# Expert blocks reordered: narrow and wide alternate from the second block on, and two wide blocks in a row stand near the end

### Which function is being tuned?

```python
top_val, top_idx = lax.top_k(logits, 4)            # 512 tokens, 32 experts
top_w = softmax(top_val)
def expert_block(e, xb):
    gu = xb @ w_gate_up[e] + b_gate_up[e]          # 1024 -> 2048, gate and up interleaved
    hid = gate * sigmoid(1.702 * gate) * (up + 1)  # gate, up clamped at 7
    return hid @ w_down[e] + b_down[e]             # 1024 -> 1024
out = h + segment_sum(expert_block rows * top_w)   # added per token
```

### What does the change do?

The places of the wide blocks become 0, 2, 4, ..., 28 and 29. Block 1 is narrow now and block 29 wide; 16 are wide as before. The routing part, which turned an expert's rank into its place with four operations on columns, now picks it from a small table that GpSimd fills early. The hardware loop over pairs of steps starts at step 3 instead of 5 (12 passes, as before), with two steps written out before it and four behind it.

```diff
-N_WIDE = 16
+WIDE = tuple(range(0, 29, 2)) + (29,)
+N_WIDE = len(WIDE)
-PAIRS = 12
+LOOP_FIRST, LOOP_STEPS, LOOPS = 3, 2, 12
+STATIC_BEFORE, STATIC_AFTER = range(1, LOOP_FIRST), range(LOOP_FIRST + LOOP_STEPS * LOOPS, 31)
...
         def wide(b):
 
-            return b <= 2 or (b < 29 and b % 2 == 0)
+            return b in WIDE
...
@@ -535,6 +554,9 @@
             step(nc.gpsimd.iota(tiec[:], pattern=[[1, 1]], base=0, channel_multiplier=-1,
                                 allow_small_or_imprecise_dtypes=True))
             step(nc.gpsimd.memset(tiec[0:1, :], SKIP))
+            for rank, n, place, apart in PLACE_RUNS:
+                step(nc.gpsimd.iota(places[:, rank:rank + n], pattern=[[apart, n]], base=place, channel_multiplier=0,
+                                    allow_small_or_imprecise_dtypes=True))
...
@@ -1116,11 +1138,8 @@
                                            op1=ALU.add).then_inc(first_ready, 1)
 
             link(nc.vector.tensor_scalar(sm[:], rank[:], float(N_WIDE), None, ALU.is_ge))
-            nc.vector.tensor_scalar(sgn[:], sm[:], -2.0, 1.0, ALU.mult, ALU.add)
-            link(nc.vector.scalar_tensor_tensor(out=side[:], in0=sm[:], scalar=-27.0, in1=rank[:], op0=ALU.mult, op1=ALU.add))
-            link(nc.vector.scalar_tensor_tensor(out=side[:], in0=side[:], scalar=2.0, in1=sgn[:], op0=ALU.subtract, op1=ALU.mult))
-            link(nc.vector.scalar_tensor_tensor(out=side[:], in0=side[:], scalar=0.0, in1=sgn[:], op0=ALU.max, op1=ALU.mult))
-            nc.vector.tensor_tensor(pos[:], side[:], rank[:], ALU.add)
+            link(nc.vector.scalar_tensor_tensor(out=gt[:], in0=iota_e[0:E, 0:E], scalar=rank[:, 0:1], in1=places[:], op0=ALU.is_equal, op1=ALU.mult))
+            nc.vector.tensor_reduce(pos[:], gt[:], AX_X, ALU.add)
...
@@ -1218,7 +1237,8 @@
 
             lows(static_step(1), (0, 1))
             gate_up(0, True)
-            tokens_low(1)
+            if wide(1):
+                tokens_low(1)
             hidden(0, True)
             lows(static_step(1), (2,))
...
-            for s in (1, 2, 3, 4):
+            for s in STATIC_BEFORE:
                 block_step(static_step(s))
-            with pe.Fori(0, PAIRS) as i:
-                for step in loop_pair(i):
+            with pe.Fori(0, LOOPS) as i:
+                for step in loop_steps(i):
                     block_step(step)
-            for s in (29, 30):
+            for s in STATIC_AFTER:
                 block_step(static_step(s))
```

More of the change, by code:

```diff
@@ L44, with place_runs @@
 ROUND = 12582912.0
-IDENT, DIST, ROUTE_CONSTS, LATE_CONSTS = 2, 4, 18, 27
+IDENT, DIST = 2, 4
 CONSTS = 16 * (3 + GROUPS + 1)
-PAIRS = 12
+LOOP_FIRST, LOOP_STEPS, LOOPS = 3, 2, 12
+STATIC_BEFORE, STATIC_AFTER = range(1, LOOP_FIRST), range(LOOP_FIRST + LOOP_STEPS * LOOPS, 31)
 PACKED = {(True, False): range(GU_P, PER_E), (False, True): range(GU_P), (False, False): range(PER_E)}
+def place_runs():
+    places = list(WIDE) + [b for b in range(E) if b not in WIDE]
+    runs = []
+    for rank, place in enumerate(places):
+        if runs and (runs[-1][2] == 1 or place - places[rank - 1] == places[rank - 1] - places[rank - 2]):
+            runs[-1][2] += 1
+        else:
+            runs.append([rank, place, 1])
+    return [(rank, n, place, places[rank + 1] - place if n > 1 else 1) for rank, place, n in runs]
+PLACE_RUNS = place_runs()
+ROUTE_CONSTS, LATE_CONSTS = 18 + len(PLACE_RUNS), 27 + len(PLACE_RUNS)
 Step = namedtuple("Step", "s now before past after done slot")
@@ L169, in build @@
         region(A0 + 57 * K + 512)
-        tier, keyr, gt = (rt([E, E], F32, n) for n in ("tier", "keyr", "gt"))
-        tiec, keyc, rank, sm, sgn, side, pos, xo, wv, first, lastb = (
-            rt([E, 1], F32, n) for n in ("tiec", "keyc", "rank", "sm", "sgn", "side", "pos", "xo", "wv", "first", "lastb"))
+        tier, keyr, gt, places = (rt([E, E], F32, n) for n in ("tier", "keyr", "gt", "places"))
+        tiec, keyc, rank, sm, pos, xo, wv, first, lastb = (
+            rt([E, 1], F32, n) for n in ("tiec", "keyc", "rank", "sm", "pos", "xo", "wv", "first", "lastb"))
         spill = rt([E, 1], BF16, "spill")
@@ L355, in later, with loop_steps @@
             return step._replace(s=s, done=more + step.done)
-        def loop_pair(i):
-            return later(static_step(5), i * (static_step(7).done - static_step(5).done), i * 2 + 5), \
-                later(static_step(6), i * (static_step(8).done - static_step(6).done), i * 2 + 6)
+        def loop_steps(i):
+            more = static_step(LOOP_FIRST + LOOP_STEPS).done - static_step(LOOP_FIRST).done
+            return [later(static_step(LOOP_FIRST + k), i * more, i * LOOP_STEPS + (LOOP_FIRST + k)) for k in range(LOOP_STEPS)]
         END = static_step(31)
@@ L462, in block_step @@
                     load(step, j, now if j < GU_P else past)
-            for s in (2, 3, 4):
+            for s in STATIC_BEFORE[1:]:
                 block_step(static_step(s))
-            with sp.Fori(0, PAIRS) as i:
-                for step in loop_pair(i):
+            with sp.Fori(0, LOOPS) as i:
+                for step in loop_steps(i):
                     block_step(step)
-            for s in (29, 30):
+            for s in STATIC_AFTER:
                 block_step(static_step(s))
@@ L635, in block_step @@
                 gather(s + 2, s * 2 + 1, rows_of(next_wide))
-            for s in (1, 2, 3, 4):
+            for s in STATIC_BEFORE:
                 block_step(static_step(s), wide(s + 2))
[L639 to L642, removed]
+            with pool.Fori(0, LOOPS) as i:
+                for k, step in enumerate(loop_steps(i)):
+                    block_step(step, any(wide(LOOP_FIRST + LOOP_STEPS * n + k + 2) for n in range(LOOPS)))
+            for s in STATIC_AFTER:
                 block_step(static_step(s), wide(s + 2))
@@ L872, in _ @@
             act.wait_ge(xidx_ready, 2)
-            for s in (1, 2, 3, 4):
+            for s in STATIC_BEFORE:
                 block_step(static_step(s), set_by(s - 1))
[L875 to L878, removed]
+            with act.Fori(0, LOOPS) as i:
+                for k, step in enumerate(loop_steps(i)):
+                    block_step(step, i * (set_by(LOOP_FIRST + LOOP_STEPS - 1) - set_by(LOOP_FIRST - 1)) + set_by(LOOP_FIRST - 1 + k))
+            for s in STATIC_AFTER:
                 block_step(static_step(s), set_by(s - 1))
@@ L1237, in block_step @@
                 lows(following(step), (0, 1, 2))
-            for s in (1, 2, 3, 4):
+            for s in STATIC_BEFORE:
                 block_step(static_step(s))
-            with dve.Fori(0, PAIRS) as i:
-                for step in loop_pair(i):
+            with dve.Fori(0, LOOPS) as i:
+                for step in loop_steps(i):
                     block_step(step)
-            for s in (29, 30):
+            for s in STATIC_AFTER:
                 block_step(static_step(s))
```

### Where does the old version spend its time?

How to read it: one execution, slowest core, us unless ns; L and a number is a source line. 1 busy time by engine, 2 the same in 40 slices (tenths; PEclk the granted TensorE clock), 3 DMA queues, 4 the chain that set the end, 5 groups by cost and what they waited for, 6 DMA issues and landing times.

```text
span 1523.6 us, 18752 instructions
## 1 busy us (share of the span) xinstructions
PE 1415.1 (93%) x6729; PEld 936.7 (61%) x6729; DVE 747.1 (49%) x669; ACT 643.0 (42%) x660; POOL 226.6 (15%) x255
## 2 busy tenths in 40 slices
PE   6999999998799999998989999898998999998885
PEld 5898777897468666574655747556474665742222
DVE  4124654655478557274562736537274472740013
ACT  5233543534157446254452635526254362631112
POOL 1000000020011112121210211232111411221010
PEclk9999999999799999999999999999999999999997
DMA  7322112338679999999999999999999999999994
GB/s 235 104 84 84 55 62 77 139 104 318 248 289 355 373 405 395 418 405 408 413 411 408 407 412 406 413 392 404 409 396 409 398 398 402 407 411 406 420 383 168
DMA packets 99657, 488.72 MB, mean 321 GB/s; under 512 B 13350, under 2 KB 37414, under 8 KB 47328
## 3 DMA queue, kind: packets, MB, share of 16 engines
q1 hardware_dynamic: 90192, 464.84, 76.2%
q0 software_dynamic: 9424, 23.33, 5.7%
HBM read 478.96 MB, written 19.14 MB: 327 GB/s over the span
## 4 chain that ended last, share of the span: by engine, by line
PE 65%; DMA 24%; DVE 4%; ACT 3%; issue 2%; SPq 1%; ACTq 0%; DVEq 0%; POOLq 0%
DMA raw<-in_w_down 21%; PE ps L1284 17%; PE ps L1285 16%; PE ps L1286 16%; PE ps L1544 4%; PE ps L1518 3%; PE ps L1563 2%; DMA raw<-in_w_gate_up 2%; DVE rlo L1216 2%; ACT whi L845 2%; PE ps L1477 1%; PE ps L1504 1%; PE ps L1359 1%; PE ps L1379 1%; SPq L449 1%
## 5 line engine op out<-in xcount | busy, mean ns | idle before, releaser
L1216 DVE TENSOR_TENSOR rlo<-raw,whi 128x2048 fp32r<-128x2048 f32 x184 | 416.4, 2293 | 120.3 <-ACT whi L845 119.4
L845 ACT ACTIVATE whi<-raw 128x2048 fp32r<-128x2048 f32 x184 | 349.7, 1913 | 131.2 <-DMA raw<-in_w_down 81.6
L1518 PE MATMUL ps<-raw,x_nar 128*64 128x512 f32 x1152 | 260.1, 597 | 13.0 <-DMA raw<-in_w_gate_up 12.7
L1284 PE MATMUL ps<-whi,xth 128*128 128x512 f32 x480 | 190.8, 397 | 2.5 <-DVE xtl L1188 2.5
L1286 PE MATMUL ps<-whi,xtl 128*128 128x512 f32 x480 | 187.7, 391 | 0.0
L1285 PE MATMUL ps<-rlo,xth 128*128 128x512 f32 x480 | 187.6, 391 | 0.0
L1518 PEld LDWEIGHTS ps<-raw,x_nar 128*64 128x64 f32 x1152 | 77.4, 136 | 171.2 <-issue 131.6
L1284 PE MATMUL ps<-whi,hth 128*128 128x512 f32 x256 | 106.7, 417 | 40.6 <-DVE rlo L1216 40.6
L1544 PE MATMUL ps<-raw,h_nar 128*64 128x512 f32 x576 | 131.2, 604 | 7.4 <-DMA raw<-in_w_down 5.5
L1200 DVE TENSOR_SCALAR gm<-ps 128x512 f32<-128x512 f32 (+1 forms) x34 | 31.9, 937 | 204.8 <-PE ps L1504 204.8
L1193 DVE TENSOR_TENSOR htl<-ps,hth 128x1024 fp32r<-128x1024 f32 x16 | 19.6, 1225 | 191.8 <-ACT hth L792 191.8
(11 more groups left out here) (300 smaller groups left out, 1881.6 us busy)
## 6 DMA issues: line engine op xcount, KB each, us to landing
raw<-in_w_gate_up SPq DMA_DIRECT2D x272, 1024.0 KB, 22.5
raw<-in_w_down SPq DMA_DIRECT2D x136, 1024.0 KB, 22.7
raw<-in_w_in SPq DMA_DIRECT2D x18, 1024.0 KB, 4.9
raw<-in_w_mix_out SPq DMA_DIRECT2D x4, 1024.0 KB, 4.8
x_in<-in_x SPq DMA_DIRECT2D x4, 512.0 KB, 5.2
raw<-in_w_attn_out SPq DMA_DIRECT2D x2, 1024.0 KB, 4.9
raw<-in_w_sgu_out SPq DMA_DIRECT2D x2, 1024.0 KB, 4.9
h<-in_x SPq DMA_DIRECT2D x1, 2048.0 KB, 9.1
```

The lines of the kernel that those rows point to most:

```text
L845: nc.scalar.activation(whi_b[split_slot(step, j)][:], raw_b[j][:], ACT.Copy).then_inc(high_made, 1)
L1216: nc.vector.tensor_tensor(rlo_b[j][:], raw_b[j][:], whi_b[split_slot(step, j)][:].bitcast(F32), ALU.subtract).then_inc(low_made, 1)
L1284: nc.tensor.matmul(out_ap, sta[0], mov[0], start=first, stop=False)
L1518: ins = nc.tensor.matmul(ps[half * HALF:(half + 1) * HALF, q, :], x_nar[:, j, :], raw_b[j][:, cols], start=(j == 0), stop=False)
```

### What were the times without the change?

| | |
|---|---|
| profiled execution | 1525.34 us |
| its span | 1523.6 us |
| TensorE (PE) busy | 1415.1 us, 93% |
| VectorE (DVE) busy | 747.1 us, 49% |
| ScalarE (ACT) busy | 643.0 us, 42% |
| weight queue (q1), share of the 16 DMA engines | 76.2% |
| HBM traffic over the span | 327 GB/s |
| expert weights of gate and up, of down | 272 and 136 transfers of 1024 KB, median 22.5 and 22.7 us from issue to landing |
| chain that ended last | PE 65%, DMA 24%, DVE 4%, ACT 3%, issue 2% |

### Did it help?

| | before | after |
|---|---|---|
| median | 1522.22 us (8 runs) | 1515.6 us (8 runs) |
| profiled execution, its span | 1525.34 us, 1523.6 us | 1514.72 us, 1513.0 us |
| PE, DVE, ACT busy | 1415.1, 747.1, 643.0 us | 1412.7, 747.2, 642.2 us |
| bytes moved by DMA | 488.72 MB | 488.72 MB |
| chain that ended last | PE 65%, DMA 24% | PE 68%, DMA 22% |

The account below looks back on a forecast made before the run. Weight transfers, with the DMA full at 406 GB/s, were taken to bound the expert part, except in the opening. There 8.2 us plus up to 3 us, less 3 us, left about 8 us: 1512.5 us, range 1507.5 to 1519 us.

Parts of the forecast that it names:

- The step on the opening: 434 to 490 us: 388 instead of 331 GB/s, 8.2 us less; the stretch to 560 us up to 3 us.
- The deduction: Opening: 3 us taken off the gain for moments in which only one or two transfers are queued.
- The end was absorbed: Two wide blocks cost TensorE about 8.6 and some 4 us more; queue 20 to 27 us deep, narrow steps should absorb it.
- The rival: Steps 29 and 30 drain the queue, DMA idles most of 12 us, opening gives 5 us: about 1526 us; slower 0.08.
- The routing change as nothing: Routing part: the change is a few short operations, counted as nothing.

Follow-up runs that it names:

- change, splits of 256 columns: Changed kernel with expert-weight splits into high and low part cut from 2048 to 256 columns, matmuls repeating those 256; 1514.11 us, ratio 0.9933 against the kernel before.

### Why was the prediction right in the main, and which of its steps were off?

The forecast was 1512.5 us, 7.8 us under the 1520.29 us known then, with a range of 1507.5 to 1519 us. Measured were 1515.6 us against 1522.22 us, a gain of 6.6 us, ratio 0.9957 [0.9945, 0.9969].

**The main cause.** A wide block (up to 128 tokens, weights split into two parts) occupies TensorE longer than a narrow one (up to 64 tokens, float32 straight from the buffer). The weights of the experts come through twelve 1 MB buffers, and for most of the kernel the transfers are the limit at about 406 GB/s. In the opening they were not: with blocks 0, 1 and 2 all wide, TensorE held each buffer so long that a new transfer found no queue in front of it (1 MB landed in 4.8 us, against 22 us later), and from 434 to 490 us the DMA moved 331 GB/s. With block 1 narrow its gate and up product ends 9.8 us earlier (8.0 us, counted from the first expert matmul of each kernel), eight buffers come free sooner, and the same stretch runs at 384 GB/s. The proof is in two runs with the same 64 extra matmuls, 14 us of them: in step 1 they delayed its gate and up product by 10.4 us, cost 10.5 us (ratio 1.0026 instead of 0.9957; 9.1 us by the length inside the trace) and brought the rate down to 309 GB/s; in step 30 they cost nothing (0.9948). And with the old order in the new code the time was the old one (1.0008).

**The step on the opening held.** I forecast 388 GB/s from 434 to 490 us and up to 406 from 490 to 560; 384 and 405 came. Over the 126 us the DMA moved 49.91 MB instead of 45.68, 4.23 MB more, which are 10.4 us at 406 GB/s. A part of these 10.4 us is not of the change: in the profiled execution the expert part began 1.85 us earlier. Over 167.33 us counted from the first expert matmul of each kernel the DMA moved 59.98 MB instead of 56.34, which is 9.0 us.

**A sharper measure than bytes** is the moment at which a transfer has landed in full. The trace keeps it for each of the 408 transfers of expert weights. This table has how far each kernel is ahead of the kernel before, in us, at the same transfer, both counted from their first expert matmul; each figure is the mean over the transfers named.

| kernel | 49 to 60 | 241 to 300 | 361 to 372 | last twelve |
|---|---|---|---|---|
| the change | 10.0 | 10.8 | 11.1 | 7.7 |
| last wide block at 30, no pair | 11.2 | 12.1 | 12.4 | 8.1 |
| change, block 30 multiplied twice | 10.2 | 12.5 | 12.5 | 8.8 |
| change, splits of 256 columns | 13.0 | 14.3 | 14.0 | 10.9 |
| change, block 1 multiplied twice | 1.2 | 2.4 | 2.9 | -1.3 |
| old order in the new code | -0.2 | 0.0 | -0.3 | -0.6 |
| old opening, pair at 26 and 27 | 1.6 | 0.2 | -0.8 | 0.0 |

**The deduction was put in the wrong place.** Without a deduction the forecast was 8.2 us for the stretch to 490 us and up to 3 us for the next, some 11 us. I took off 3 us for moments of the opening in which only one or two transfers would be queued. The opening gave 10.0 us by its end and 10.8 to 11.1 us in the long middle, so hardly any of the 3 us was due there; after 434 us no transfer landed in less than 5.9 us.

**The end was absorbed only in part, and that is the step that missed.** The forecast was that the narrow steps near the end would absorb the wide block that moves there, at no cost. The two wide steps did cost TensorE more time, and the queue never ran empty: the shortest landing time of transfers issued between 1350 and 1370 us was 15.3 us, well above the 4.8 us of an empty queue. Yet of a lead of 11.1 us the last twelve transfers have 7.7 left; 3.4 us are lost behind transfer 372, which lands at about 1400 us. All five kernels with a narrow block 1 lose 3.1 to 4.3 us there, also the one that gained next to nothing in the opening, and the two kernels with the old opening lose 0.3 us and nothing. I had no term for this loss. The total came out close because a deduction that was hardly due stood where this one was due: that is luck.

**Why the end costs 3 us is open.** It is not the pair of wide blocks 28 and 29: without a pair, with the last wide block at 30, the loss was 4.3 us and the ratio 0.9957 again, and a pair added to the old opening gave 1.0006 where the same code without one gave 1.0008. It is not the splits of the weights (3.1 us lost with an eighth of them), and more work on TensorE does not add to it (3.7 us lost with 14 us more in step 30). What the five kernels share is one wide block more behind the opening, with the last one at place 29 or 30. The DMA moves 416 to 419 GB/s in the last narrow steps and 406 in the mixed middle, so one block less in that tail costs the 12.6 MB of a block 0.9 us, an estimate from these two rates and a part of the loss at most.

The mean rate does not show this loss rightly. From 1300 us to the last landing of weights in the chain of waits (1488.0 us before, 1478.4 us after) it is 403 GB/s before and 396 after; but the run with extra work in step 30 fell another 2.5 MB behind between 1360 and 1420 us and ended as early. The reason stands below, under what the runs showed of the hardware.

**The rival did not come.** The route by which the time would have gone to 1526 us, two wide steps that empty the queue, needed more than the pair and even more than the pair with 14 us of extra work behind it, where the shortest landing was 7.3 us and no time was lost.

**The routing change as nothing** held too (five operations on columns became two): 1.0008 [0.9998, 1.0017] for the new routing and loops with the old order.

### What carries over to other kernels?

Where transfers are the limit, the order of the compute steps matters only in stretches where the queue is empty. Look for them with the time from issue to landing (4.8 us there, over 20 us elsewhere) and the rate, not with the busy share of the compute engine, which was 100% in the slow opening and in the repaired one. Put the steps that free buffers fastest first, and move the slow ones to where the queue is deep: 14 us of extra work were worth 10.5 us in step 1 and nothing in step 30. Still, count the end of the stream as well: of some 11 us gained in the opening here, about 3 were lost again near the end.

And do not turn a mean rate into a time without a control. Start the windows of two kernels at the same event: here the expert part began 1.85 us earlier after the change, and fixed windows read 10.4 us worth of bytes where aligned ones read 9.0. A length from a fixed start to a fixed end inside the trace came nearest to the timed runs (7.8 against 6.6 us).

### What did the runs show of the hardware?

The DMA does not stop as one. In single 2 us windows, the kernel after:

```profile
1468.00:1470.00 2.00, 1.46 (x10) 0.48 (x8) 0.00 (x0) 0.00 (x0) 0.00 (x0) 1.00 1.03 430
1472.00:1474.00 2.00, 2.00 (x12) 0.52 (x10) 1.23 (x3) 1.41 (x5) 1.17 (x2) 1.00 0.57 238
1476.00:1478.00 2.00, 1.88 (x8) 0.43 (x8) 0.00 (x0) 0.00 (x0) 0.00 (x0) 1.00 0.52 217
1480.00:1482.00 2.00, 1.27 (x7) 0.77 (x5) 0.00 (x0) 1.02 (x2) 0.00 (x0) 1.00 0.48 201
```

and the kernel with the extra work in step 30:

```profile
1472.00:1474.00 2.00, 2.00 (x14) 0.69 (x12) 1.24 (x3) 1.57 (x5) 0.79 (x3) 1.00 1.02 426
1476.00:1478.00 2.00, 1.45 (x10) 0.49 (x8) 0.00 (x0) 0.00 (x0) 0.00 (x0) 1.00 1.05 434
1480.00:1482.00 2.00, 1.92 (x11) 0.90 (x7) 0.00 (x0) 0.38 (x1) 0.00 (x0) 1.00 0.97 406
```

After the change the share falls from 1.03 to about one half at 1472 us and stays there at some 210 GB/s; the kernel before does the same from 1480 us (0.49 and 209 GB/s from 1480 to 1482). In the kernel with extra work in step 30 the share is still 0.97 at 1480 to 1482 us.

The trace shows why, because it keeps each of the sixteen counts that a transfer adds to its semaphore. Of the down piece that the kernel after issued at 1449.59 us, eight counts came from 1461.5 to 1463.8 us and the other eight from 1471.8 to 1478.4 us. The Trainium skill ("DMA: Bandwidth & Descriptors", section "Why a DMA increments its semaphore by 16 and not by 1") says that the up to 16 engines of a transfer finish independently and that only the full count of 16 means that all data has landed. The trace agrees: the piece counted as landed after 28.80 us, when its slower half was in.

The distance between the two halves grows along the kernel. From the eighth count of a transfer to its sixteenth the mean is 1.4 us in the first twelve transfers of the kernel before, 7.8 us in transfers 121 to 180 and 17.5 us in the last twelve; in the change it is 1.1, 8.9 and 14.6 us. With the extra work in step 30 it falls to 3.7 us in transfers 373 to 384: the shallow queue held back the half that was ahead, and since only the half behind sets the end, no time was lost. So a mean rate over 16 engines is not the progress of the slowest of them. Which engines fall behind, and why, no run here shows.

The DMA stayed near 406 GB/s from 560 us on and reached 416 to 434 in short windows. The same page of the Trainium skill (section "Where 436 GB/s comes from") puts the ceiling of the 16 ports at 435.2 GB/s. The traces agree over stretches of 20 us and more, none of which read above 424 GB/s; one slice of 1.4 us between 434 and 490 us of the kernel after read 451 GB/s, so for so short a slice they do not.

A full queue showed as a landing time of 20 to 29 us for 1 MB, and an empty one as 4.8 us. VectorE and ScalarE's traffic for the splits, 426 us of busy time less in the middle stretch of 700 us, changed the rate there by 1 GB/s.

One more size: the first half of block 1's gate and up product took 10.06 us for 32 matmuls where the second took 7.02 us. The granted clock was at its lower level (1.2 GHz, 0.50 of full) from 430 to 434 us and 0.77 in the mean from 434 to 440, after a stretch from 370 to 400 us in which TensorE was busy for 12.8 of 30 us. The kernel with block 1 multiplied twice was busy for 12.6 us in that stretch and had the full clock from 434 to 440 us, so that stretch alone does not decide when the lower clock comes.
